# First layer's attention projected token-major, in groups of four heads

### Which function is being tuned?

```python
def fox_mixer(h, w_in, f_bias, q_g, k_g, w_out):          # h = rms_norm(x)
    q, k, v, f = jnp.split(h @ w_in, [2048, 4096, 6144], axis=-1)   # f: 16 columns
    q = rms_norm(q.reshape(b, s, 16, 128), q_g)
    k = rms_norm(k.reshape(b, s, 16, 128), k_g)
    c = jnp.cumsum(jax.nn.log_sigmoid(f + f_bias), axis=1)
    logits = einsum('bqhd,bkhd->bhqk', q, k) * 128 ** -0.5 + (c_q - c_k)   # causal, else -inf
    o = einsum('bhqk,bkhd->bqhd', softmax(logits), v)
    return o.reshape(b, s, 2048) @ w_out
```

### What does the change do?

Q and K are projected token-major like V, four heads (512 columns, 24 units) at a time. Squares are summed along the free axis on VectorE (`sq`, `rd`, `ln`, `qn`), and q and k are then transposed (`qt`, `qe`). The decay c is written once to DRAM and read back to all partitions (`send`, `spread`: 16 x 256 values to 128 partitions); VectorE adds it with the mask in the pass that takes the row maximum (`mx`). P is divided ahead of its transpose (`pn`), and V is stationary in the last product, which gives the output with the head dimension on the partitions at once. The order of the first transposes, preparations and conversions changes, and the sum of x's squares is issued earlier in the list in all four norms (`sum`). The core of the diff:

```diff
-        OUT_EARLY = 6
+        OUT_EARLY = 4
...
         def fox_plan():
             steps = []
...
+            for p in range(FOX_GROUPS + 1):
+                h, a, m = 4 * p, 4 * (p - 1), 2 * p
+                new = {7: [("sq", m), ("rd", m), ("ln", m), ("qn", m)],
+                       9: [("qt", 2 * m), ("qe", 2 * m)],
+                       10: [("qt", 2 * m + 1), ("qe", 2 * m + 1)],
+                       15: [("sq", m + 1), ("rd", m + 1), ("ln", m + 1), ("qn", m + 1)],
+                       16: [("bm", p)],
+                       17: [("qt", 2 * m + 2), ("qe", 2 * m + 2)],
+                       18: [("S", h), ("S", h + 1), ("qt", 2 * m + 3), ("qe", 2 * m + 3), ("mx", h), ("mx", h + 1)],
+                       19: [("ex", h), ("ex", h + 1)],
+                       20: [("S", h + 2), ("S", h + 3), ("pn", h), ("pn", h + 1), ("mx", h + 2), ("mx", h + 3)],
+                       21: [("ex", h + 2), ("ex", h + 3)],
+                       22: [("PT", h), ("pn", h + 2), ("pn", h + 3)],
+                       23: [("PT", h + 1), ("evac_f", p)]}
+                old = {0: [("PT", a + 2), ("PV", a), ("oh", a)], 1: [("PT", a + 3), ("PV", a + 1), ("oh", a + 1)],
+                       2: [("PV", a + 2), ("oh", a + 2)], 3: [("PV", a + 3), ("oh", a + 3)]}
+                first = {0: [("xt", 0, 1), ("prep", 0, 3), ("ss", 0, 2)], 1: [("xt", 0, 2), ("ss", 0, 3)], 3: [("xt", 0, 3)],
+                         4: [("tab", 0), ("sum", 0)], 5: [("rcol", 0), ("stats", 0)],
+                         7: [("unit", U_FOX + F_AT, "f", 0, 0), ("unit", U_FOX + F_AT + 1, "f", 0, 1)],
+                         8: [("gain", 0)], 10: [("f1", 0)], 11: [("f2", 0)], 12: [("send", 0)], 14: [("spread", 0)]}
+                for i in range(24 if p < FOX_GROUPS else OUT_EARLY):
+                    if p < FOX_GROUPS:
+                        steps.append(("unit", fox_unit(24 * p + i), "QKV"[i // 8], p, i % 8))
+                        steps += new.get(i, [])
+                    else:
+                        steps.append(("unit", U_FOX_OUT + i, "o", 0, i))
+                    if p == 0:
+                        steps += first.get(i, [])
+                    else:
+                        steps += old.get(i, [])
             return steps
...
+            def fox_load(p, i):
+                u = fox_unit(24 * p + i)
+                load(u, rows(fox_in, 2 * (i % 8), 2, fox_cols[i // 8] + 512 * p, 512), u % RAW)
+            for q, units in enumerate(((0, 1), (2, 3), (4,), (5,))):
                 for t in range(TT):
                     c = slice(512 * q, 512 * q + 512)
                     sp.dma_start(xk[:, t, c], x[0, t * P:(t + 1) * P, c]).then_inc(x_land[q], 16)
-                fox_load(0, q)
+                for i in units:
+                    fox_load(0, i)
...
+                elif kind == "send":
+                    act.wait_ge(v_c, 1)
+                    act.dma_start(c_rows, nc_k[P - FOX_H:P, :]).then_inc(b_land, 16)
+                elif kind == "spread":
+                    act.wait_ge(b_land, 16)
+                    act.dma_start(bt[:, :, 1:3, :].rearrange("p h a c -> p h (a c)"),
+                                  c_rows.rearrange("h t -> (h t)").partition_broadcast(P)
+                                  .rearrange("p (h t) -> p h t", h=FOX_H)).then_inc(b_land, 16)
+                elif kind == "sq":
+                    m = n
+                    b = group_bank("QK"[m % 2], m // 2)
+                    act.wait_ge(unit_done, fox_unit(24 * (m // 2) + 8 * (m % 2) + 7) + 1)
+                    act.wait_ge(a_rc, 1)
+                    act.wait_ge(a_ss, 4)
+                    if m:
+                        act.wait_ge(f_rd, m)
+                    for t in range(TT):
+                        last = act.activation(sqj[:, t, :], ps[:, b + t, :], ACT.Square, scale=rcol[:, t:t + 1])
+                    last.then_inc(f_sq, 1)
+                elif kind == "ln":
+                    act.wait_ge(f_rd, n + 1)
+                    act.activation(lnh[:, :], ssh[:, :], ACT.Ln, bias=eps[:, 0:1], scale=1.0 / FOX_D).then_inc(f_ln, 1)
+                    act.wait_ge(f_ln, n + 1)
+                    if n:
+                        act.wait_ge(f_qn, n)
+                    act.activation(rh[:, :], lnh[:, :], ACT.Exp, scale=-0.5).then_inc(f_rk, 1)
+                elif kind == "qe":
+                    p, m, e = n // 4, n // 2, n % 2
+                    act.wait_ge(f_qt, n + 1)
+                    act.wait_ge(v_gain, 1)
+                    if p:
+                        act.wait_ge(p_s, 4 * p)
+                    act.activation((kT if m % 2 else qT)[:, 2 * e:2 * e + 2, :], ps[:, 7, :].rearrange("p (h t) -> p h t", h=2),
+                                   ACT.Copy, scale=(kg if m % 2 else qg)[:, 0:1]).then_inc(f_qe, 1)
+                elif kind == "evac_f":
+                    act.wait_ge(unit_done, fox_unit(24 * n + 23) + 1)
+                    if n:
+                        act.wait_ge(p_pv, 4 * n)
+                    b = group_bank("V", n)
+                    for t in range(TT):
+                        last = act.activation(vt[:, t, :], ps[:, b + t, :], ACT.Copy, scale=rcol[:, t:t + 1])
+                    last.then_inc(f_v, 1)
...
-                    r, b = n % 4, head_bank(n)
-                    act.activation(pr[:, r, 0, :], ps[:, b, 0:P], ACT.Exp, bias=nm[:, r, 0:1],
-                                   accum_out=ls[:, r, 0:1])
-                    act.activation(pr[:, r, 1:3, :], ps[:, b, P:3 * P].rearrange("p (a c) -> p a c", a=2),
-                                   ACT.Exp, bias=nm[:, r, 1:2], accum_out=ls[:, r, 1:2]).then_inc(a_ex, 1)
+                    r = n % 4
+                    act.activation(pr[:, r, 0:P], sc[:, n % 2, 0:P], ACT.Exp, bias=nm[:, r, 0:1], accum_out=ls[:, r, 0:1])
+                    act.activation(pr[:, r, P:3 * P], sc[:, n % 2, P:3 * P], ACT.Exp, bias=nm[:, r, 1:2],
+                                   accum_out=ls[:, r, 1:2]).then_inc(a_ex, 1)
...
-                elif kind == "stats":
+                elif kind == "sum":
                     dve.wait_ge(a_ss, 4 * n + 4)
                     dve.reduce_sum(ssum[:, :], ssp[:, :, :], AX_X).then_inc(v_ss, 1)
...
+                elif kind == "rd":
+                    dve.wait_ge(f_sq, n + 1)
+                    if n:
+                        dve.wait_ge(f_ln, n)
+                    dve.reduce_sum(ssh[:, :], sqj[:, :, :].rearrange("p t (h d) -> p (t h) d", d=FOX_D), AX_X).then_inc(f_rd, 1)
+                elif kind == "qn":
+                    b = group_bank("QK"[n % 2], n // 2)
+                    dve.wait_ge(f_rk, n + 1)
+                    dve.wait_ge(a_rc, 1)
+                    if n:
+                        dve.wait_ge(f_qt, 2 * n)
+                    heads = lambda a: a.rearrange("p (h d) -> p h d", d=FOX_D)
+                    for t in range(TT):
+                        last = dve.scalar_tensor_tensor(heads(qtok[:, t, :]), heads(ps[:, b + t, :]), rcol[:, t:t + 1],
+                                                        rh[:, 4 * t:4 * t + 4, None].to_broadcast([P, 4, FOX_D]), ALU.mult, ALU.mult)
+                    last.then_inc(f_qn, 1)
+                elif kind == "bm":
+                    g4 = slice(4 * n, 4 * n + 4)
+                    causal = mask[:, None, :].to_broadcast([P, 4, P])
+                    dve.wait_ge(b_land, 2 * 16)
+                    dve.wait_ge(f_land, 4 * 16)
+                    tt(bt[:, g4, 0, :], bt[:, g4, 1, :], causal, ALU.add)
+                    tt(bt[:, g4, 2, :], bt[:, g4, 2, :], causal, ALU.add).then_inc(v_bm, 1)
...
-                elif kind == "S":
+                elif kind == "mx":
                     r, b = n % 4, head_bank(n)
                     dve.wait_ge(p_s, n + 1)
-                    dve.reduce_max(mx[:, r, 0:1], ps[:, b, 0:P], AX_X)
-                    dve.reduce_max(mx[:, r, 1:2], ps[:, b, P:3 * P], AX_X).then_inc(v_mx, 1)
+                    dve.wait_ge(v_bm, n // 4 + 1)
+                    if n >= 2:
+                        dve.wait_ge(a_ex, n - 1)
+                    for t, cols in enumerate((slice(0, P), slice(P, 3 * P))):
+                        last = dve.tensor_tensor_reduce(sc[:, n % 2, cols], ps[:, b, cols],
+                                                        bt[:, n, :, :].rearrange("p a c -> p (a c)")[:, cols], 1.0, 3 * NEG,
+                                                        ALU.add, ALU.max, mx[:, r, t:t + 1])
+                    last.then_inc(v_mx, 1)
                     dve.wait_ge(v_mx, n + 1)
                     dve.tensor_scalar(nm[:, r, :], mx[:, r, :], -1.0, None, ALU.mult).then_inc(v_nm, 1)
-                elif kind == "PT":
+                elif kind == "pn":
                     r = n % 4
                     dve.wait_ge(a_ex, n + 1)
                     dve.reciprocal(rl[:, r, :], ls[:, r, :]).then_inc(v_rl, 1)
-                elif kind == "on":
-                    dve.wait_ge(p_pv, n + 1)
```

(156 more changed lines are left out.)

154 lines of the change are left out of this document (63 added, 91 removed).

### Where does the old version spend its time?

How to read it: one execution, slowest core, us unless ns; L and a number is a source line. 1 busy time by engine, 2 the same in 40 slices (tenths; PEclk the granted TensorE clock), 3 DMA queues, 4 the chain that set the end, 5 groups by cost and what they waited for, 6 DMA issues and landing times.

```text
span 2225.7 us, 31777 instructions
## 1 busy us (share of the span) xinstructions
PE 2183.9 (98%) x11808; PEld 1876.4 (84%) x11808; DVE 1314.2 (59%) x1557; ACT 1040.3 (47%) x1365; POOL 3.9 (0%) x9
## 2 busy tenths in 40 slices
PE   6999999999999999999999998999999999999999
PEld 5888888888888888888888887788888888888887
DVE  4545545556666766664444676456766676664443
ACT  5444554454444444444444565444444444443333
POOL 0000000000000000000000000000000000000000
PEclk9999999999999999999999999999999999999999
DMA  6555554556666666655555442455565656565554
GB/s 195 145 150 143 152 152 142 180 171 190 188 189 188 185 192 188 187 191 190 189 190 185 152 124 95 133 181 175 180 194 177 198 179 197 179 198 196 193 194 165
DMA packets 239152, 388.95 MB, mean 175 GB/s; under 512 B 12860, under 2 KB 85340, under 8 KB 239068
## 3 DMA queue, kind: packets, MB, share of 16 engines
q1 hardware_dynamic: 238432, 387.52, 56.2%
q10 hardware_dynamic: 636, 0.28, 0.0%
HBM read 385.65 MB, written 2.10 MB: 174 GB/s over the span
## 4 chain that ended last, share of the span: by engine, by line
PE 97%; DVE 1%; ACT 1%; issue 0%; DMA 0%; ACTq 0%; DVEq 0%
PE ps L1030 37%; PE ps L1040 30%; PE ps L1036 19%; PE ps L1147 2%; PE ps L1144 2%; PE ps L1146 2%; PE ps L1207 1%; PE ps L1297 1%; PE ps L1118 1%; PE ps L1259 1%; PE ps L1293 1%; ACT whi L563 0%; PE ps L1268 0%; PE ps L1298 0%; DVE wlo L784 0%
## 5 line engine op out<-in xcount | busy, mean ns | idle before, releaser
L1030 PE MATMUL ps<-hs,whi 128*128 128x512 f32 x3632 | 929.1, 398 | 1.1 <-DVE wlo L784 1.1
L1030 PEld LDWEIGHTS ps<-hs,whi 128*128 128x128 f32 x3632 | 659.2, 190 | 125.9 <-issue 5.8
L784 DVE TENSOR_TENSOR wlo<-raw,whi 128x1024 fp32r<-128x1024 f32 x376 | 460.3, 1225 | 512.3 <-ACT whi L563 512.2
L563 ACT ACTIVATE whi<-raw 128x1024 fp32r<-128x1024 f32 x378 | 399.8, 1059 | 480.9 <-PE ps L1040 361.3
L790 DVE TENSOR_TENSOR wlo<-raw,whi 128x1024 fp32r<-128x1024 f32 x352 | 425.5, 1223 | 289.6 <-ACT whi L570 289.4
L570 ACT ACTIVATE whi<-raw 128x1024 fp32r<-128x1024 f32 x352 | 371.2, 1060 | 471.5 <-PE ps L1036 471.5
L1036 PEld LDWEIGHTS ps<-hs,wlo 128*128 128x128 f32 x3616 | 495.2, 191 | 36.2
L1036 PE MATMUL ps<-hs,wlo 128*128 128x256 f32 x3616 | 505.5, 283 | 0.0
L1040 PE MATMUL ps<-whi,gs 128*128 128x512 f32 x1408 | 348.7, 390 | 0.0
L1040 PEld LDWEIGHTS ps<-whi,gs 128*128 128x128 f32 x1408 | 264.1, 188 | 54.4
L1040 PE MATMUL ps<-wlo,gs 128*128 128x512 f32 x704 | 188.8, 390 | 0.0
(11 more groups left out here) (143 smaller groups left out, 1076.9 us busy)
## 6 DMA issues: line engine op xcount, KB each, us to landing
raw<-in_ffn_w_up SPq DMA_DIRECT2D x352, 512.0 KB, 4.3
raw<-in_ffn_w_down SPq DMA_DIRECT2D x176, 512.0 KB, 3.6
raw<-in_fox_w_in SPq DMA_DIRECT2D x98, 512.0 KB, 3.7
raw<-in_swa_w_in SPq DMA_DIRECT2D x40, 512.0 KB, 3.5
raw<-in_fox_w_out SPq DMA_DIRECT2D x32, 512.0 KB, 3.6
raw<-in_swa_w_out SPq DMA_DIRECT2D x32, 512.0 KB, 3.6
xk<-in_x SPq DMA_DIRECT2D x8, 256.0 KB, 6.9
out_x<-xk SPq DMA_DIRECT2D x8, 256.0 KB, 4.5
```

The lines of the kernel that those rows point to most:

```text
L563: act.activation(whi[slot][:, :], raw[slot][:, :], ACT.Copy).then_inc(hi_ready, 1)
L784: tt(wlo[slot][:, :], raw[slot][:, :], whi[slot][:, :].bitcast(F32), ALU.subtract).then_inc(lo_ready, 1)
L1030: return pe.matmul(ps[:, bank, :], whi[slot][:, c:c + P], moving.rearrange("p h t -> p (h t)"), start=first, stop=last)
```

### How long did it take before?

| what | value |
|---|---|
| median of 3 runs | 2227.14 us |
| the profiled execution, own time | 2227.44 us |
| its span | 2225.7 us |
| TensorE busy (matmul) | 2183.9 us, 98% |
| TensorE weight loads, busy | 1876.4 us, 84% |
| VectorE busy | 1314.2 us, 59% |
| ScalarE busy | 1040.3 us, 47% |
| the chain that ended last, by engine | PE 97%, DVE 1%, ACT 1% |
| read from HBM | 385.65 MB, 174 GB/s over the span |

### Faster or slower?

New time over old: 0.9713, so faster.

The changed kernel takes 2163.72 us (median of 4 runs, 2160.44 to 2163.97) against 2226.59 us in the same comparison: a ratio of 0.9713, 95% interval 0.9701 to 0.9725. It is 62.9 us faster, where 39 us were forecast. The profiled execution's span is 2162.1 us.

What follows compares the result with a forecast made beforehand. TensorE, with 97% of the chain that ended last, was taken as the bound. 2227 - 36 (TensorE work) - 7 (earlier sums) + 6 (new waits) = 2190 us; predicted 2188 us, between 2173 and 2204 us.

Steps and rivals of the forecast that it cites:

- Decay and mask products removed: In the attention scores on TensorE: dropping the decay and mask products saves 1.36 us a head, 21.8 us over 16 heads.
- Sums of squares by matmul removed: On TensorE: 16 matmuls that summed squares go, 0.86 us each, saving 13.8 us.
- More transposes: On TensorE: 64 transposes of q and k added, 32 transposes back removed; 32 more net cost 2.7 us.
- I count 3 us for the shorter matmuls that go: Weight units: same 6,144 streamed columns in 12 matmuls of 512 instead of 16 or 24, saving 3 us.
- Sums of x's squares earlier: TensorE waits 13.1 us for these sums in four places; issuing the sum earlier gives 7 us back.
- The start's new order I take as neutral: At the kernel's start: the new order was counted as neither gain nor cost.
- New waits: Longer serial chain to transposed k, about 1 us in each of four groups, plus 2 us for the first group's decay broadcast.

### Why was the prediction wrong: idle time at the start was left out?

The forecast was 2188 us, 39 us faster, with a range down to 2173 us; measured are 2163.72 us, 62.9 us faster. The main cause of the gain was seen rightly: matmuls left an engine that is busy 98% of the time and carries 97% of the chain that ended last, and the two kinds of removed product measured 23.5 and 14.6 us, 38 of the 62.9 us. What failed is the treatment of TensorE's idle time, at the start above all: the new order of the start, taken as worth nothing, measured 14.4 us.

- **Decay and mask products removed, forecast 21.8 us** (1.36 us a head, read from start to start). With these products alone left out, the kernel before took 2203.30 instead of 2226.80 us: 23.5 us. Right to within 2 us. The score products that stay, which the forecast left as they are, got shorter too (0.65 instead of 0.90 us a head), and part of that was lost again between the steps.
- **Sums of squares by matmul removed, forecast 13.8 us** (16 at 0.86 us). With one such product put back 16 times into the changed kernel, it took 14.6 us longer, 13.0 us by the traces' spans. Right.
- **More transposes, forecast 2.7 us of cost.** Sixteen sets of four take 0.35 us each in the trace after, 5.6 us, and the 32 that left took some 2 us: 3.6 us more. About right, as read from the traces; no run tried it alone.
- **"I count 3 us for the shorter matmuls that go".** With the changed kernel's projections cut into the old lengths, the same columns took 6.1 us longer, and a weight unit 2.79 to 2.88 us instead of 2.72 us. Mis-sized by half. By the units, the 640 extra matmuls cost 9.6 us, 15 ns each, of which a part fell into time in which TensorE had stood. The Trainium skill (TensorE: Matmul & The Clock Gate, section "Wait — 56ns, not 53.3ns?") puts the fixed cost of a matmul beside its columns at about 2.5 ns at the full clock; as an estimate that makes 1.6 us of the 640 extra matmuls. The 15 ns measured here are six times the page's figure, and the measurement decides.
- **Sums of x's squares earlier, forecast 7 us.** Alone in the kernel before, in three of the four norms, this gave 12.4 us; in the changed kernel's trace the parts with these three norms are 9.9 us shorter. The forecast counted only part of the idle time, which is 7.6 us in these three places. Behind one of the waits the granted clock had fallen to 1.2 GHz for part of the next unit (0.59 on the mean of 3 us), and that wait of 2.54 us cost 4.1 us; but in the changed kernel the stage with this wait gave back only 2.8 us, as its granted clock was 0.96 on the mean, as before the change. The first norm was not among these three.
- **"The start's new order I take as neutral".** This is the step that failed most: 0 us forecast, 14.4 us measured when the kernel before got a start in much the same order, and nothing else (2212.35 instead of 2226.74 us); in the changed kernel's trace some 12 us remain for the start. The profile page before had shown TensorE at six tenths in the first fortieth of the span, and the trace two waits of 5.5 and 4.3 us with the clock at 0.85 and 0.66 in the stretches around them. The first stood behind the sum of squares, for which ScalarE's last squares came late; the second behind the decay's chain on VectorE, ahead of the first q. Moving the squares on ScalarE alone gave nothing (0.6 us, within the uncertainty): VectorE then reached the sum only behind the conversions of three units, and TensorE still waited 4.5 us. The gain came when the sum and the decay's chain moved too; how much each of these gave stays open.
- **New waits, 6 us of cost.** The chain to the transposed q and k costs 1.6 us of waiting in all, not 4. The broadcast of the decay held VectorE for 5.6 us, but TensorE went on with units already converted and lost 0.3 us at the scores behind it.

The parts tried alone add up to 71.0 us (23.5 + 14.6 + 6.1 + 12.4 + 14.4). From that go some 3.6 us for the transposes and 1.9 us for new waits, which leaves 65.5 us where 62.9 us were measured. The 2.6 us between them are within the uncertainty of the runs, whose intervals reach up to 4 us to either side; a part may be the 2.2 us that the changed kernel still waits at its first norm, which the kernel before with the reordered start does not. As three of the parts were measured in the kernel before and two in the changed one, the sum is a check on the account and no proof of each term. The sum of 2190 us was 26 us too high: 14.4 us are the start, 5.4 the sums, 4.1 the waits that did not come, 3.1 the shorter matmuls and 2.5 the removed products, less 0.9 for the transposes and the 2.6 us left over.

### What carries over to other kernels?

When the bounding engine is busy 98% of the time, read its few idle stretches one by one before calling a reordering neutral: a wait is worth more than its length where the clock falls behind it, which it does behind some waits and not behind others of the same length. When the work that ends last at a wait is moved, look for what will end last in its place: with the squares moved alone, the sum stood behind conversions instead. A step that is cheap in itself (here a sum of 0.16 us) should not stand in an engine's order behind conversions that wait for the very engine that waits for it. Where whole products left TensorE, their distances from start to start held as forecasts to within 2 us (23.5 us measured for 21.8, 14.6 for 13.8); the cost of a product's length, which the forecast did not read from rows, did not (6.1 us for 3).

### What did the runs show of the hardware?

- A float32 score product costs less without company: a head's two products take 0.90 us from start to start between decay and mask products (0.32 and 0.58 us) and 0.65 us alone, with the same columns.
- Cutting a 512-column product into two of 256 costs some 15 ns each time (2.88 against 2.72 us for a unit with 12 such cuts gives 13 ns; 2.79 against 2.72 us with 4 cuts gives 18 ns).
- A short wait does not always bring the clock down. TensorE waited 2.18 us at the first norm of the changed kernel, and the unit behind it ran at a granted clock of 1.00 in 2.84 us; with shorter matmuls in the same kernel it waited 2.15 us at the same place, and the unit behind it ran at 0.62, in part at 1.2 GHz, and took 4.45 us.
- The 2 MB broadcast from 16 KB in DRAM landed 15.0 us after its issue while the weights kept streaming. In the table by stretch of the kernel after, it stands at 70 to 80 us with 346 GB/s in all, and TensorE is busy 9.66 of 10 us:

```profile
70.00:80.00 10.00, 9.66 (x49) 7.89 (x48) 4.29 (x5) 5.41 (x8) 0.00 (x0) 1.00 0.97 346
```
